# A decoder layer by hand-written engine streams: reordered waits in the front, and the expert bias added by row groups

## The chip, the cores and the metric

One core of a Trainium2 chip. The metric is the device time of one execution in microseconds (us); the kernel's time is the median of three runs. Five engines run their own instruction streams: PE (TensorE, matmuls), DVE (VectorE), ACT (ScalarE), POOL (GpSimd) and SP (SyncE, which here only issues DMAs). They meet at semaphores.

## The reference, cut to what matters

One layer for 512 prompt tokens and 8 sample tokens (batch rows of one token each, with a cache of the last 128 keys and values), width 1024, all float32:

```python
def layer_forward(h, ple, cache_k, cache_v, ...):
    z = rmsnorm(h, g_mix) @ w_in                      # 1024 -> 512+512+512+128+128
    u  = gelu(z[..., :512]);  va = layernorm(gelu(z[..., 512:1024]), ln_v_g, ln_v_b)
    q, k, vb = z[..., 1024:1536], z[..., 1536:1664], z[..., 1664:]
    ya = u * (tril(w_sp) @ va + b_sp)                 # per chunk of 128, 8 groups
    yb = sliding_window_attention(q, k, vb, sinks, alibi)   # 8 heads, 2 kv heads, window 128
    h = h + concat(rmsnorm(ya), rmsnorm(yb)) @ w_o
    h = h + moe(rmsnorm(h), ...)
    return h + sigmoid(rmsnorm(h) @ w_ple_gate) * (ple @ w_ple_proj), new_k, new_v, va

def moe(x, ...):                                      # top-4 of 32 experts
    logits = x @ w_router + b_router
    top_val, top_idx = top_k(logits, 4);  gates = softmax(top_val)
    # rows sorted by expert, padded to blocks of 128; per block:
    hid = xb @ w_gu[e] + b_gu[e]                      # 1024 -> 2048
    y   = clamped_swiglu(hid) @ w_dn[e] + b_dn[e]
    # out[token] += gate * y
```

For the sample tokens the keys and values are the 127 newest of the cached 128 rows and the new row.

## The kernel before

The program is one block with a stream for each engine, written out by hand in program order; semaphores (`wait_ge`, `then_inc`) tie the streams. Each engine executes its stream in order, so an instruction that waits holds all behind it on its engine. Tokens lie in five tiles: 0 to 3 are the prompt's 128 rows each, tile 4 (`NT`) the 8 sample rows. Every float32 product is split into a high and a low half: ACT writes the high half (`z_hi`, `mix_hi`, `hi`, `x_hi`), DVE the rest (`z_lo`, `mix_lo`, `lo`, `x_lo`), and PE does three products of 128x512 (hi hi, lo hi, hi lo; L78, in the expert loop L2308 and L2311).

The front (to about 275 us in the trace) does, tile by tile: norm of the tokens and transposes on PE (L1931); the input projection (`z`); attention and the spatial gating; their norms (`y_norm` L395, its squares and root `y_squares`, `y_root`), the turned normed rows (`y_turned` high, `y_low` low); the output projection `mixed` with `h_add` (L1594), which adds it to the token rows; the norm `h_norm` and its turned rows; the router (`route`, `choose` L510) and each token's place in its expert's block (`positions`, `place` L532). From the places POOL scatters token numbers into a slot table (`scatter` L863), and a matmul per tile (`first_rows` L2236) gives `idx_in`, the tokens of block 0. POOL then gathers their normed rows from DRAM (`xg<-hn_rows`), PE turns them (`turn_x` L2279), ACT and DVE split them (`x_hi`, `x_lo` L1725). DRAM holds the normed rows because SP stored them (`hn_rows<-hn` L731).

The expert loop has one block of 128 rows for each of the 32 experts (further blocks only if an expert has over 128 rows; `any_extra` and `n_extra` say whether, and each engine reads `n_extra` in `blocks()`). Weights come in pieces of 1 MB into eight slots (`w_slot`), eight for gate and up (L2308, L2311), four for down (L2329, L2334). The stream of block b on PE opens with the bias of gate and up: `ones_r` (128 x 128 ones) times `bias_sb`, of which two rows hold the high and low half of 2048 biases and 126 are zero (L2300). POOL fetches the bias, the next rows and their indices for the block ahead.

The window tiles `k_win` and `v_win` (128 partitions) take 127 cached rows by one DMA and the new row by another (L691, L692). `sample_sum(1)` adds the two partial sums of the sample tokens' second projection half, and ACT reads its result (`read(1, 4)`, L991) ahead of the exponentials of tile 0 (L1018). `scores(0)` is DVE's part of tile 0's attention scores (L1443 to L1456).

The code that the change touches, with the profile's line numbers:

## Time and profile before

| | |
|---|---|
| median of three runs | 1505.95 us (1503.68 to 1505.96) |
| the profiled execution | 1505.67 us, span 1504.3 us |
| PE busy | 1436.6 us, 96% of the span |
| DVE, ACT, POOL busy | 82%, 69%, 12% |
| DMA | 465.89 MB, 310 GB/s over the span |
| granted PE clock, mean | 0.98 |

The page lists each engine's busy share, the span in 40 slices, the queues, the costliest lines and the DMA issues. The trace can be asked for single stretches: a timeline gives each instruction's start, duration, source line and tiles, and in brackets how long its engine was idle before it and what released it. Consecutive rows of one line are merged (x4). A DMA instruction's row is its issue on the engine, not the transfer. The time of a loop is read from the engine that has no idle time in it.

### The profile page before, as it was taken

How to read it: one execution, taken by the hardware profiler on the slowest of the kernel's cores; microseconds unless marked ns; L12 is line 12 of the kernel's file. 1: busy time of each engine (PE TensorE's matmuls, PEld its weight loads, DVE VectorE, ACT ScalarE, POOL GpSimd, SP SyncE). 2: the span in 40 equal slices, each digit the busy share in tenths (PEclk: the TensorE clock that was granted, in tenths of full speed). 3: DMA queues.
4: the chain of work that ended last, by engine and by line, in shares of the span. 5: the costliest groups of instructions: out<-in, count | busy, mean ns of one | idle time of the engine just before them, and what ended most of it. 6: DMA issues, size and time to landing. Idle time of an engine off the chain costs nothing. (4 is left out here: it accounts for less than half of the span.)

```text
span 1504.3 us, 20978 instructions
## 1 busy us (share of the span) xinstructions
PE 1436.6 (96%) x6853; PEld 1183.0 (79%) x6853; DVE 1240.4 (82%) x1059; ACT 1041.2 (69%) x978; POOL 185.0 (12%) x238
## 2 busy tenths in 40 slices
PE   5989996799999999999999999999999999999996
PEld 5768774688888888888888888888888888888674
DVE  4337845899888988889999999988889888998876
ACT  5468612587777777777777777777777777777654
POOL 7000013201111111111111111111111111110000
PEclk8999997899999999999999999999999999999998
DMA  9013423799999999999999999999999999998631
GB/s 328 24 68 103 168 86 150 271 413 400 383 372 368 382 370 366 376 384 359 376 374 365 367 366 377 367 372 372 371 376 370 373 368 383 364 371 293 234 137 43
DMA packets 108536, 465.89 MB, mean 310 GB/s; under 512 B 19050, under 2 KB 24690, under 8 KB 75738
## 3 DMA queue, kind: packets, MB, share of 16 engines
q1 hardware_dynamic: 93482, 445.24, 78.0%
q0 software_dynamic: 14400, 18.94, 3.5%
q10 hardware_dynamic: 624, 1.31, 0.3%
q8 instruction: 18, 0.29, 0.1%
q14 instruction: 12, 0.10, 0.0%
HBM read 457.50 MB, written 24.96 MB: 321 GB/s over the span
## 5 line engine op out<-in xcount | busy, mean ns | idle before, releaser
L1719 DVE TENSOR_TENSOR pair_lo<-w_slot,pair_hi 128x2048 fp32r<-128x2048 f32 x384 | 870.8, 2291 | 112.0 <-ACT pair_hi L1186 112.0
L1186 ACT ACTIVATE pair_hi<-w_slot 128x2048 fp32r<-128x2048 f32 x384 | 737.1, 1922 | 244.9 <-PE bank L2311 175.3
L2308 PE MATMUL bank<-pair_hi,xg_hi 128*128 128x512 f32 x1024 | 274.7, 390 | 0.0
L2308 PE MATMUL bank<-pair_hi,xg_lo 128*128 128x512 f32 x1024 | 274.0, 389 | 0.0
L2311 PE MATMUL bank<-pair_lo,xg_hi 128*128 128x512 f32 x1024 | 273.8, 389 | 0.0
L2308 PEld LDWEIGHTS bank<-pair_hi,xg_hi 128*128 128x128 f32 x1024 | 192.8, 188 | 40.7
L2308 PEld LDWEIGHTS bank<-pair_hi,xg_lo 128*128 128x128 f32 x1024 | 192.3, 188 | 40.6
L2311 PEld LDWEIGHTS bank<-pair_lo,xg_hi 128*128 128x128 f32 x1024 | 192.2, 188 | 39.9
L2329 PE MATMUL bank<-pair_hi,aT_hi 128*128 128x512 f32 x496 | 135.6, 395 | 0.0
L2334 PE MATMUL bank<-pair_lo,aT_hi 128*128 128x512 f32 x496 | 132.8, 390 | 0.0
L2329 PE MATMUL bank<-pair_hi,aT_lo 128*128 128x512 f32 x496 | 132.6, 389 | 0.0
L2329 PEld LDWEIGHTS bank<-pair_hi,aT_lo 128*128 128x128 f32 x496 | 93.1, 188 | 19.5
L2334 PEld LDWEIGHTS bank<-pair_lo,aT_hi 128*128 128x128 f32 x496 | 93.1, 188 | 19.3
L2329 PEld LDWEIGHTS bank<-pair_hi,aT_hi 128*128 128x128 f32 x496 | 90.8, 188 | 17.2
L78 PE MATMUL bank<-half_hi,xT_hi 128*128 128x512 f32 (+1 forms) x176 | 71.1, 404 | 5.1 <-DVE half_lo L273 3.4
L908 POOL DMA_INDIRECT xg<-hn_rows,idx_in x32 | 35.5, 1110 | 295.2 <-PE bank L2279 282.7
L78 PE MATMUL bank<-half_lo,xT_hi 128*128 128x512 f32 (+1 forms) x176 | 68.0, 387 | 0.0
L78 PE MATMUL bank<-half_hi,xT_lo 128*128 128x512 f32 (+1 forms) x176 | 67.8, 385 | 0.0
L925 POOL DMA_INDIRECT expert_rows<-y_sb,idx_out x32 | 41.6, 1301 | 208.1 <-DMA idx_out<-slot_table 111.4
L1207 ACT ACTIVATE gate_sb<-bank 128x512 f32<-128x512 f32 x64 | 34.8, 596 | 35.0 <-PE bank L2311 35.0
L915 POOL DMA_DIRECT2D bias_sb<-bias_rows x31 | 19.1, 617 | 283.5 <-issue 243.3
L920 POOL DMA_DIRECT2D idx_out<-slot_table x32 | 17.9, 560 | 224.1 <-DMA xg<-hn_rows,idx_in 204.5
(350 smaller groups left out, 1491.0 us busy)
## 6 DMA issues: line engine op xcount, KB each, us to landing
w_slot<-in_w_gu SPq DMA_DIRECT2D x256, 1024.0 KB, 7.1
w_slot<-in_w_dn SPq DMA_DIRECT2D x128, 1024.0 KB, 7.1
raw<-in_w_in SPq DMA_DIRECT2D x3, 2048.0 KB, 22.9
y_in<-expert_rows SPq DMA_DIRECT2D x3, 2048.0 KB, 11.0
raw<-in_w_o SPq DMA_DIRECT2D x2, 2048.0 KB, 8.6
raw<-in_w_ple_gate SPq DMA_DIRECT2D x2, 2048.0 KB, 11.9
uq<-in_x_prompt SPq DMA_DIRECT2D x4, 512.0 KB, 7.7
x_rows<-in_x_prompt SPq DMA_DIRECT2D x4, 512.0 KB, 5.8
```

Source lines behind the costliest of these rows:

```text
L78: last = nc.tensor.matmul(out, a(cx), b[:, cw, 0:cols], start=start and i == 0 and j == 0, stop=stop and i == len(chunks) - 1 and j == 2)
L908: pool.indirect_dma_start(xg[:], None, hn_rows, bass.IndirectOffsetOnAxis(idx_in[:, 0:1], 0), bounds_check=last_token, oob_is_err=False).t ...
L915: pool.dma_start(bias_sb[0:2, :].rearrange("s (q n) -> s q n", q=NQ).bitcast(F32), bias_rows[:, :, e, :]).then_inc(bias_landed, 16)
L920: pool.dma_start(idx_out[:], slot_table[bass.ds(b * P, P), :] if not isinstance(b, int) else slot_table[b * P:(b + 1) * P, :]).then_inc(id ...
L925: pool.indirect_dma_start(expert_rows, bass.IndirectOffsetOnAxis(idx_out[:, 1:2], 0), y_sb[:], None, bounds_check=last_row, oob_is_err=Fal ...
L1186: nc.scalar.activation(pair_hi[pair(b, k)][:], w_slot[k + down][:], ACT.Copy).then_inc(hi_ready, 1)
L1207: nc.scalar.activation(gate_sb[:, p * CB:(p + 1) * CB], bank[:, p, :], ACT.Gelu_apprx_sigmoid).then_inc(gate_ready, 1)
L1719: mine(nc.vector.tensor_tensor(pair_lo[pair(b, k)][:], w_slot[k + down][:], pair_hi[pair(b, k)][:].bitcast(F32), ALU.subtract), lo_ready)
L2308: nc.tensor.matmul(bank[:, n, :], x[:, c, :], w_hi[:, n * CB:(n + 1) * CB], start=False, stop=False)
L2311: last = nc.tensor.matmul(bank[:, n, :], xg_hi[:, c, :], w_lo[:, n * CB:(n + 1) * CB], start=False, stop=c == KC - 1)
L2329: nc.tensor.matmul(bank[:, first_bank + s, :], a[:, 2 * j + i, :], w_hi[:, i * D + s * CB:i * D + (s + 1) * CB], start=j == 0 and i == 0 a ...
L2334: last = nc.tensor.matmul(bank[:, first_bank + s, :], aT[0][:, 2 * j + i, :], w_lo[:, i * D + s * CB:i * D + (s + 1) * CB], start=False, s ...
```

## The change

Nine edits, all in one kernel:

1. The window tiles take 126 cached rows by one DMA, the 127th by a second, the new row by a third.
2. On DVE `scores(0)` stands before `sample_sum(1)`.
3. `z_hi(0)` and `z_lo(0)` stand behind tile 1's turned rows, not tile 2's.
4. `y_norm(2)` moves behind `mix_lo(2)`; `y_norm(4)`, `y_low(4)`, ACT's `y_turned(4)` move ahead of `h_add(0, 0)`, `h_add(0, 1)`, `h_root(0)`.
5. The sample tile's residual rows lie on partitions 32 to 39, so that `h_add` adds in two instructions.
6. SP stores the last tile's normed rows ahead of four weight loads.
7. On POOL the scatter of tile 3 moves behind the gather, and the bias ahead of it; ACT clears `bias_sb` behind `hi(0, 0)`.
8. Four of the five `first_rows` matmuls stand before `positions(4)`, the counts of each expert (`counts`) behind the fifth; the reads of `n_extra` move behind `turn_x(0)`, `x_hi(0)`, `x_lo(0)`, and `lo(0, 0)`, `lo(0, 1)` ahead of the gates.
9. The bias tile is 128 x 512: each group of 32 partitions holds one quarter of the 2048 biases in two rows, and four matmuls of 32 rows write four banks. Two DMAs fetch it.

```diff
-    x_res = [x_rows[t % NT][0:ROWS[t], :] for t in range(TILES)]
+    x_res = [x_rows[t][:] for t in range(NT)] + [x_rows[0][32:32 + NS, :]]
...
-    bias_sb = scratch("bias_sb", [P, 2 * D], F32R)
+    bias_sb = scratch("bias_sb", [P, CB], F32R)
+    o += (2 * D - CB) * 4
@@ sync
-                sp.dma_start(win[0:P - 1], cache[0, :, 1:P].rearrange("b s k d -> s b (k d)")).then_inc(win_landed, 16)
+                for rows in (slice(0, P - 2), slice(P - 2, P - 1)):
+                    sp.dma_start(win[rows], cache[0, :, rows.start + 1:rows.stop + 1].rearrange("b s k d -> s b (k d)")).then_inc(win_landed, 16)
...
-                if t == NT:
-                    expert0(range(4, 8))
                 sp.wait_ge(hn_ready, t + 1)
                 sp.dma_start(rows_of(hn_rows, t), hn[t % 2][0:ROWS[t], :]).then_inc(hn_stored[t % 2], 16)
+            expert0(range(4, 8))
@@ gpsimd
-            for t in range(NT):
+            for t in range(NT - 1):
                 pool.wait_ge(slots_ready, t + 1)
                 scatter(t, slot_i)
+            pool.wait_ge(bias_clear, 1)
+            for part in range(2):
+                pool.dma_start(bias_sb[part:P:32, :].bitcast(F32), bias_rows[part, :, 0, :]).then_inc(bias_landed, 16)
...
-            pool.wait_ge(slots_ready, TILES)
-            scatter(NT, slot_i)
-            pool.wait_ge(bias_clear, 1)
-            pool.dma_start(bias_sb[0:2, :].rearrange("s (q n) -> s q n", q=NQ).bitcast(F32),
-                           bias_rows[:, :, 0, :]).then_inc(bias_landed, 16)
+            for t in (NT - 1, NT):
+                pool.wait_ge(slots_ready, t + 1)
+                scatter(t, slot_i)
@@ scalar
-                if t == 2:
+                if t == 1:
                     z_hi(act, 0)
...
+            y_turned(NT)
             h_root(0)
-            y_turned(NT)
...
             act.wait_ge(mix_done, 2 * TILES)
+            hi(0, 0)
             act.wait_ge(h_stored, 16 * TILES)
...
-            nc.scalar.activation(bias_sb[:].rearrange("p (n c) -> p n c", c=P), ident[:].unsqueeze(1).to_broadcast([P, 2 * D // P, P]),
+            nc.scalar.activation(bias_sb[:].rearrange("p (n c) -> p n c", c=P), ident[:].unsqueeze(1).to_broadcast([P, CB // P, P]),
                                  ACT.Copy, scale=0.0).then_inc(bias_clear, 1)
-            hi(0, 0)
             hi(0, 1)
-            x_hi(0)
             hi(0, 2)
             hi(0, 3)
+            x_hi(0)
+            act.wait_ge(extra_known, 1)
+            nb = blocks(act)
@@ vector
+            scores(0)
             sample_sum(1)
-            scores(0)
...
-            for t in range(NT - 1):
+            for t in range(NT - 2):
                 y_norm(dve, mine, t)
...
             y_low(0)
             mix_lo(dve, 2)
+            y_norm(dve, mine, NT - 2)
...
-                    mine(nc.vector.tensor_copy(uq[0:R, t, cols], bank[32:32 + R, mix_bank(w, t), :]))
+                    mine(nc.vector.tensor_tensor(uq[0:R, t, cols], bank[32:32 + R, mix_bank(w, t), :], x_res[t][:, cols], ALU.add))
                     mine.settle()
-                    mine(nc.vector.tensor_tensor(uq[0:R, t, cols], bank[0:R, mix_bank(w, t), :], uq[0:R, t, cols], ALU.add))
-                    mine.settle()
-                    mine(nc.vector.tensor_tensor(uq[0:R, t, cols], uq[0:R, t, cols], x_res[t][:, cols], ALU.add), h_ready)
+                    mine(nc.vector.tensor_tensor(uq[0:R, t, cols], bank[0:R, mix_bank(w, t), :], uq[0:R, t, cols], ALU.add), h_ready)
...
+            y_norm(dve, mine, NT)
             h_add(0, 0)
             y_low(3)
-            y_norm(dve, mine, NT)
...
+            y_low(NT)
             h_add(0, 1)
             h_norm(0)
-            y_low(NT)
...
+            lo(0, 0)
+            lo(0, 1)
             mine.settle()
             mine(nc.vector.tensor_tensor(gates[:], top[:, :, 0:TOPK], top[:, :, 0:1].to_broadcast([P, TILES, TOPK]),
                                          ALU.subtract), gate_in)
@@ tensor
+            first_rows(range(NT))
             positions(NT)
-            first_rows()
-
-            pe.wait_ge(extra_known, 1)
-            nb = blocks(pe)
+            first_rows(range(NT, TILES))
+            counts()
...
                 for n in range(4):
-                    nc.tensor.matmul(bank[:, n, :], ones_r[:], bias_sb[:, n * CB:(n + 1) * CB], start=True, stop=False)
+                    rows = slice(32 * n, 32 * n + 32)
+                    nc.tensor.matmul(bank[:, n, :], ones_r[rows, :], bias_sb[rows, :], start=True, stop=False)
...
             turn_x(0)
+            pe.wait_ge(extra_known, 1)
+            nb = blocks(pe)
             gate_up(0)
```

What the moves make of the streams at three places follows, before and after, with the semaphores that a row waits for.

DVE at the start of attention, before (`uq` holds the sum of the sample tokens, `probs_115` tile 0's scores, `half_lo_58` a projection half):

```order
L1402 COPY uq<-bank 8x4x64 [waits z_done,alibi_ready,consts_landed]
L1402 COPY uq<-bank 8x4x64
L1404 TENSOR_TENSOR uq<-uq,bank 8x4x64 [waits dve_step]
L1404 TENSOR_TENSOR uq<-uq,bank 8x4x64
L1443 SCALAR_TENSOR_TENSOR probs_115<-bank,alibi 128x4x128 [waits score_done,zs_ready]
L1448 TENSOR_REDUCE stats_118<-probs_115 128x4 [waits score_read]
L1452 TENSOR_TENSOR stats_118<-stats_118,sink_b 128x4 [waits dve_step]
L1454 TENSOR_SCALAR stats_118<-stats_118 128x4 [waits dve_step]
L1456 TENSOR_TENSOR stats_118<-sink_b,stats_118 128x4 [waits dve_step]
L273 TENSOR_TENSOR half_lo_58<-raw_49,half_hi_55 128x2048 [waits z_done,p_hi,raw_landed_0]
```

and after:

```order
L1446 SCALAR_TENSOR_TENSOR probs_115<-bank,alibi 128x4x128 [waits score_done,alibi_ready,consts_landed]
L1451 TENSOR_REDUCE stats_118<-probs_115 128x4 [waits score_read]
L1455 TENSOR_TENSOR stats_118<-stats_118,sink_b 128x4 [waits dve_step]
L1457 TENSOR_SCALAR stats_118<-stats_118 128x4 [waits dve_step]
L1459 TENSOR_TENSOR stats_118<-sink_b,stats_118 128x4 [waits dve_step]
L1405 COPY uq<-bank 8x4x64 [waits z_done]
L1405 COPY uq<-bank 8x4x64
L1407 TENSOR_TENSOR uq<-uq,bank 8x4x64 [waits dve_step]
L1407 TENSOR_TENSOR uq<-uq,bank 8x4x64
L273 TENSOR_TENSOR half_lo_58<-raw_49,half_hi_55 128x2048 [waits p_hi,z_done,raw_landed_0,zs_ready]
```

The four rows of `sample_sum(1)` now stand behind the five of `scores(0)`, and so does all that ScalarE does behind reading that sum.

SP and POOL at the end of the front, before. SP first (`hn_174` is the last tile's normed rows, `w_slot` the weights of expert 0):

```order
L731 DMA hn_rows<-hn_175 128x1024 [waits hn_ready]
L725 DMA h_rows<-uq 8x1024 [waits h_ready]
L717 DMA w_slot_95<-in_w_gu 128x2048
L717 DMA w_slot_96<-in_w_gu 128x2048
L717 DMA w_slot_97<-in_w_gu 128x2048
L717 DMA w_slot_98<-in_w_gu 128x2048
L731 DMA hn_rows<-hn_174 8x1024 [waits hn_ready]
L598 TENSOR_LOAD n_extra [waits extra_known]
```

and after:

```order
L733 DMA hn_rows<-hn_175 128x1024 [waits hn_ready]
L729 DMA h_rows<-uq 8x1024 [waits h_ready]
L733 DMA hn_rows<-hn_174 8x1024 [waits hn_ready]
L721 DMA w_slot_95<-in_w_gu 128x2048
L721 DMA w_slot_96<-in_w_gu 128x2048
L721 DMA w_slot_97<-in_w_gu 128x2048
L721 DMA w_slot_98<-in_w_gu 128x2048
L601 TENSOR_LOAD n_extra [waits extra_known]
```

POOL at the same place, before (a tile's scatter is a row and the x3 below it; the first two rows here are tile 3's):

```order
L867 DMA slot_table<-token_place,slot_i 6400x2 [waits slots_ready]
L867 DMA slot_table<-token_place,slot_i 6400x2 x3
L881 DMA xg<-hn_rows,idx_in 128x1024 [waits hn_stored_1,xg_clear,hn_stored_0]
L867 DMA slot_table<-token_place,slot_i 6400x2 [waits slots_ready]
L867 DMA slot_table<-token_place,slot_i 6400x2 x3
L886 DMA bias_sb<-bias_rows 2x4x512 [waits bias_clear]
```

and after:

```order
L879 DMA bias_sb<-bias_rows 4x512 [waits bias_clear]
L879 DMA bias_sb<-bias_rows 4x512
L887 DMA xg<-hn_rows,idx_in 128x1024 [waits hn_stored_1,xg_clear,hn_stored_0]
L870 DMA slot_table<-token_place,slot_i 6400x2 [waits slots_ready]
L870 DMA slot_table<-token_place,slot_i 6400x2 x3
L870 DMA slot_table<-token_place,slot_i 6400x2 [waits slots_ready]
L870 DMA slot_table<-token_place,slot_i 6400x2 x3
```

The store of the normed rows moved ahead of four loads on SP; on POOL the bias moved ahead of the gather and a tile's scatters behind it.

PE at the same place, before (the bank of L2230 to L2234 holds positions and counts, that of L2240 the first rows):

```order
L2230 MATMUL bank<-chosen_sum,ones 8x32 [waits chosen_ready,place_read]
L2231 MATMUL bank<-chosen,before 8x32
L2233 MATMUL bank<-chosen_sum,ones 128x32
L2234 MATMUL bank<-chosen,ones 128x32
L2240 MATMUL bank<-token_from,in_first 128x1 [waits place_read] x5
L598 TENSOR_LOAD n_extra [waits extra_known]
L598 ISA x2
L2279 MATMUL bank<-ident,xg 128x128 [waits xg_landed,ones_ready]
L2279 MATMUL bank<-ident,xg 128x128 x7
L2300 MATMUL bank<-bias_sb,ones_r 128x512 [waits bias_landed]
L2300 MATMUL bank<-bias_sb,ones_r 128x512 x3
L2308 MATMUL bank<-pair_hi_103,xg_hi 128x512 [waits hi_ready,xg_lo_ready,xg_hi_ready]
```

and after (the same rows are L2232, L2233, L2245, L2246 and L2239):

```order
L2239 MATMUL bank<-token_from,in_first 128x1 [waits place_read] x4
L2232 MATMUL bank<-chosen_sum,ones 8x32 [waits chosen_ready,place_read]
L2233 MATMUL bank<-chosen,before 8x32
L2239 MATMUL bank<-token_from,in_first 128x1 [waits place_read]
L2245 MATMUL bank<-chosen_sum,ones 128x32
L2246 MATMUL bank<-chosen,ones 128x32
L2282 MATMUL bank<-ident,xg 128x128 [waits xg_landed,ones_ready]
L2282 MATMUL bank<-ident,xg 128x128 x7
L601 TENSOR_LOAD n_extra [waits extra_known]
L601 ISA x2
L2304 MATMUL bank<-bias_sb,ones_r 128x512 [waits bias_landed]
L2304 MATMUL bank<-bias_sb,ones_r 128x512 x3
```

Four of the five first-row matmuls moved ahead of the positions of the last tile, the counts behind the fifth, and the read of `n_extra` behind the transposes of the gathered rows.

## Rows read from the trace of the kernel before

**Rows 1.** Windows: busy (count) PE, PEld, DVE, ACT, POOL; then clock, DMA share, GB/s.

```profile
80.00:100.00 20.00, 15.18 (x72) 12.37 (x71) 6.31 (x18) 10.73 (x25) 0.00 (x0) 0.85 0.34 120
...
300.00:400.00 100.00, 100.00 (x466) 83.33 (x466) 93.28 (x58) 78.69 (x58) 10.67 (x13) 1.00 1.00 404
400.00:1400.00 1000.00, 998.25 (x4631) 830.59 (x4630) 899.88 (x566) 756.65 (x564) 113.19 (x138) 1.00 0.97 368
```

**Rows 2.** TensorE's waits to 300 us: total, times, longest.

```profile
PE bank L78 <- DVE xT_lo L1574: 1.7, 1, 1.7
```

**Rows 3.** Timeline of SP's queue, 40 to 95 us: start, duration, line, operation.

```profile
44.46 22.83 SPq L692 DMA_DIRECT2D k_win<-k_nat  x1
...
67.80 23.31 SPq L692 DMA_DIRECT2D v_win<-v_nat  x1
```

**Rows 4.** Page, part 6: DMA issues, KB each, median us to landing.

```profile
xg<-hn_rows,idx_in POOLq DMA_INDIRECT x33, 7.5
...
out<-k_win SPq DMA_DIRECT2D x1, 512.0 KB, 9.4
```

**Rows 5.** Timeline of TensorE, 90 to 101 us.

```profile
95.31 1.12 PE L2030 MATMUL bank<-ident,k_win 128*128 128x128 f32 x4 [4.82 <-DMA v_win<-v_nat]
```

**Rows 6.** Timeline, 73 to 76 us, ScalarE and VectorE.

```profile
73.47 1.28 ACT L1018 ACT_TABLE_LOAD   x1 [1.67 <-DVE uq L1404]
...
75.25 0.16 DVE L1456 TENSOR_TENSOR stats<-sink_b,stats 128x4 f32<-128x4 f32 x1
```

**Rows 7.** Timeline of SP's queue, 240 to 264 us.

```profile
245.69 2.21 SPq L717 DMA_DIRECT2D w_slot<-in_w_gu  x4
248.26 0.29 SPq L731 DMA_DIRECT2D hn_rows<-hn  x1
```

**Rows 8.** Timeline of POOL, 236 to 274 us.

```profile
259.48 1.05 POOL L881 DMA_INDIRECT xg<-hn_rows,idx_in  x1 [4.04 <-DMA hn_rows<-hn]
```

**Rows 9.** Timeline of VectorE, 250 to 303 us.

```profile
256.48 0.16 DVE L545 TENSOR_SCALAR idx_in<-bank 128x1 int32<-128x1 f32 x1 [2.78 <-PE bank L2240]
...
263.92 4.49 DVE L1719 TENSOR_TENSOR pair_lo<-w_slot,pair_hi 128x2048 fp32r<-128x2048 f32 x2 [3.41 <-ACT pair_hi L1186]
...
269.53 4.49 DVE L1719 TENSOR_TENSOR pair_lo<-w_slot,pair_hi 128x2048 fp32r<-128x2048 f32 x2
...
279.04 2.29 DVE L1719 TENSOR_TENSOR pair_lo<-w_slot,pair_hi 128x2048 fp32r<-128x2048 f32 x1 [1.56 <-ACT pair_hi L1186]
...
288.10 4.48 DVE L1719 TENSOR_TENSOR pair_lo<-w_slot,pair_hi 128x2048 fp32r<-128x2048 f32 x2
```

**Rows 10.** Timeline of TensorE, 250 to 303 us.

```profile
263.73 1.94 PE L2279 MATMUL bank<-ident,xg 128*128 128x128 f32 x8 [7.29 <-DMA xg<-hn_rows,idx_in]
271.51 2.07 PE L2300 MATMUL bank<-bias_sb,ones_r 128*128 128x512 f32 x4 [5.84 <-DMA bias_sb<-bias_rows]
273.38 1.80 PE L2308 MATMUL bank<-pair_hi,xg_hi 128*128 128x512 f32 x4
...
292.25 1.07 PE L2311 MATMUL bank<-pair_lo,xg_hi 128*128 128x512 f32 x4
```

**Rows 11.** The same stretch, the start of block 1.

```profile
300.69 1.17 PE L2300 MATMUL bank<-bias_sb,ones_r 128*128 128x512 f32 x4
301.70 1.08 PE L2308 MATMUL bank<-pair_hi,xg_hi 128*128 128x512 f32 x4
```

**Rows 12.** Timeline of TensorE, 101.5 to 104 us.

```profile
102.09 1.13 PE L1987 MATMUL bank<-kT,qT 64*128 64x256 f32 x8
103.16 0.50 PE L78 MATMUL bank<-half_hi,xT_hi 128*128 128x512 f32 x1
103.49 0.40 PE L78 MATMUL bank<-half_lo,xT_hi 128*128 128x512 f32 x1
```

**Rows 13.** Lines L2149 and L2300: shortest/median/longest ns, first and last start.

```profile
L2149 PE MATMUL bank<-va,wspT x16: 379/379/435, 157.5 to 160.8; 128*128 128x256 f32 x16
...
L2300 PE MATMUL bank<-bias_sb,ones_r x128: 389/397/792, 271.5 to 1362.4; 128*128 128x512 f32 x128
```

48 lines of the change are left out of this document (23 added, 25 removed).

## The prediction

> **What bounds the kernel now.** I read the busy time by stretches first, then TensorE's waits up to 300 us, then the neighbourhood of each wait on the other engines. From 300 us to the tail TensorE is busy without a gap: 100.00 of 100 us and 998.25 of 1000 us, at the full clock (1.00 granted, the 2.4 GHz level), with VectorE at 90% and the DMA engines at 0.97 to 1.00 of their time [rows 1]. So the expert loop is TensorE's own instruction stream, and there an edit counts only if it shortens that stream. In the first 300 us (the front) TensorE waits, and what ends late there moves all that follows. Four of these waits belong to this change: 4.82 us at 95.31 for the value window [rows 5], 1.7 us for VectorE's low halves [rows 2], 7.29 us at 263.73 for the gathered rows and 5.84 us at 271.51 for the bias [rows 10].
>
> **The window loads, 127 rows to 126 and one.** The load of 127 rows holds SP's queue: the one-row DMA behind it took 22.83 us to issue for keys, and 23.31 us for values [rows 3], though the same window of 128 rows later leaves in 9.4 us [rows 4]. So values land at about 95 us, and TensorE waits 4.82 us [rows 5]. Its clock is then at the lower level for a while: the granted mean of 80 to 100 us is 0.85, so 0.15 x 20 = 3.0 us are lost [rows 1]. If 126 rows go like 128, keys land some 10 us after 44 and values before 80, and both losses go: -7.8. If 126 go like 127: 0. I take -7.8, since a load of nearly the same size does 9.4. The Trainium skill ("DMA: Bandwidth & Descriptors", section "Why a DMA increments its semaphore by 16 and not by 1") says that a transfer is spread over the largest number up to 16 that divides its slowest dimension, hence 1 for 127 and 14 for 126; that agrees with the issue times, and by it the term is -7.8 too.
>
> **scores(0) ahead of sample_sum(1).** This one costs. ScalarE's exponentials of tile 0 stand behind its read of sample_sum(1), and their table load, 1.28 us at 73.47, was released by the last instruction of that sum [rows 6]. The five VectorE instructions of scores(0) that now come first end at 75.25 + 0.16 = 75.41 [rows 6], so the sum ends 2.0 us later, the table load ends at 76.8 instead of 74.75, and the exponentials, which before could not begin until 75.41, begin 1.3 later. TensorE waits for them already: +1.3 (bounds 0 and +2.0).
>
> **Orders of the norms.** y_norm(2) behind mix_lo(2) lets y_low(0) start earlier; the 1.7 us wait on xT_lo [rows 2] shrinks by less than half, since the transposes and ScalarE's copy of that tile, which the low half follows, stay where they are: -0.7 (bounds 0, -1.7). z_hi(0), z_lo(0) after tile 1 bring the first half forward, but its second half follows the same four instructions, and y_turned(3..4), y_low(4) against h_root(0), h_add(0, 1) exchange one wait for another of like size: 0 for both (bounds -1.2 and +3.0, what the lower clock cost near 95 us, if a longer gap lowers it once).
>
> **The end of the front.** Before, the last tile's normed rows are stored at 248.26, behind four loads of 1 MB issued from 245.69 [rows 7]; the gather waits for it until 259.48 [rows 8] and lands at 263.73 [rows 10]: 4.2 us. With the store ahead of the loads, the last thing the gather needs is idx_in, at 256.48 [rows 9]. That comes earlier too: the last tile's sum has two instructions instead of three, and four of the five matmuls of the first-row sum are issued ahead of positions(4) and the counts behind it, so of the 2.78 us wait about 2 go. So idx_in comes at 253.8 and the gather at 254.7. It now runs beside the loads: 4.2 us would give 259, the 7.5 us of the loop's gathers [rows 4] 262.2. ones_r is the other condition of turn_x(0): lo(0, 0) and lo(0, 1), 4.49 together [rows 9], now stand ahead of it, and with the gates' chain it comes at about 261.4. I take turn_x(0) at 262, from 263.73: -1.7. Then xg_lo no longer has those 4.49 us ahead of it: it ends at about 266.4 instead of 269.53 [rows 9]. The bias (cleared behind hi(0, 0), once the stores have landed) has its two DMAs ahead of the gather, so it lands no later than the gathered rows: the 5.84 us wait goes, and what is late next is xg_lo: the first product starts at 266.5 instead of 273.38 [rows 10], -6.9, and part of that is given back. VectorE's list from there is the old one: lo(0, 2) now starts at 267.5 (I allow 1 us for the read of n_extra that stands there now) instead of 269.53, and the 1.56 us that it waited at 279.04 go, as ScalarE follows TensorE. lo(0, 6), the first half of the row at 288.10, so ends 3.6 earlier, at 286.8; its products began at 292.25 [rows 9, 10] and want it at 285.35. TensorE waits 1.5 there: -6.9 + 1.5 = -5.4. Bounds: -3 (the gather lands at 265) and -7.5 (nothing given back). POOL's scatters of tiles 3 and 4 stand behind the gather now, ahead of the fetch for block 1; one tile's scatters stood there before, and TensorE had no wait for that fetch. I cost it at 0; each us by which the fetch came late would be one of TensorE's.
>
> **The bias by row groups.** Before, each of 32 blocks begins with four matmuls of 128 rows and 512 columns: 301.70 - 300.69 = 1.01 us [rows 11]; 31 of these sets lie in the loop with nothing beside them. Now four matmuls of 32 rows use four row groups and four banks. Only attention shows row groups: eight matmuls of 64 rows and 256 columns, in two groups, from 102.09 to 103.16: 1.07 us [rows 12]. Full-height ones of that width take (160.8 - 157.5) / 15 = 0.22 each [rows 13], so eight in series would be 1.76, and four pairs 0.88. They run side by side, with 0.19 left for the change of shape behind them; the product that follows is 0.50 long, 0.1 longer than the next [rows 12]. The entry into the row groups is not in these rows; I take 0.17, a little under the exit (bounds 0 and 0.3). Four groups at once: one pass, 1.01 / 4 = 0.25, with 0.19 + 0.1 + 0.17 = 0.46 for the switch there and back, is 0.71, a gain of 0.30 a block: 31 x -0.30 = -9.3. Bounds: one pass and no switch cost at all, -0.76 x 31 = -24 (with a third of the switch left, 0.40, it is -0.61 x 31 = -19); the four in series with the whole switch, +0.46 x 31 = +14. The Trainium skill ("TensorEngine Tiling (Array Packing)", Key Properties) says that a change of tiling mode drains the engine, which speaks against the change; the 0.46 us above is what the trace shows of it. The rest of the loop must keep up for the gain to stay: blocks are (1362.4 - 300.7) / 30 = 35.4 us apart [rows 13], so 0.3 us less is 0.9% more traffic than 368 GB/s, and 300 to 400 us ran at 404 [rows 1]; POOL's second bias DMA falls into its long waits.
>
> **Sum.** -7.8 + 1.3 - 0.7 - 5.4 = -12.6 in the front, -9.3 in the loop: -21.9. The profiled run took 1505.67 (span 1504.3 and 1.4 around it), 0.3 under the median of 1505.95: 1505.67 - 21.9 = 1483.8, on the median's footing 1484.
>
> **Rivals.**
> - A small switch cost in the row groups: 1505.9 - 12.6 - 19 = 1474. For it: the two groups of attention run side by side. Against: the 1.07 us, not 0.88. The Trainium skill ("TensorE: Matmul & The Clock Gate", Part 3, packing) gives four row groups of this size as 3.07 times as fast; by that 1.01 would become 0.33, -0.68 x 31 = -21, and the time 1472.
> - The row groups save nothing: the drain eats the gain (1505.9 - 12.6 = 1493), or the four run in series with one switch (+14, 1507.3). For it: only two groups are seen side by side. Against: the pairs.
> - 126 rows stay on one engine, so that the window's part does not do what it says: TensorE waits as before and the 1.3 of the exponentials is absorbed in that wait: 1484 + 6.5 = 1490.5. For it: 22.83 us at 127 rows and no row of 126. Against: 9.4 us at 128.
> - Slower: each matmul of a new row group waits until the one before it has drained. Then four passes of 0.25 with about 0.24 around every one, the larger part of a switch, make 1.01 into about 1.95, +0.94 x 31 = +29, 1505.9 - 12.6 + 29 = 1522. It decides from 12.6 / 31 = 0.41 us lost a block. For it: a change of groups was never seen four ways. Against: pairs that alternate groups, four times in 1.07 us.
>
> **How the numbers follow.** The forecast, with its terms inside their bounds, 0.52 (own range 1476 to 1490); small switch cost 0.13; nothing saved 0.18, of which 0.05 in series; one engine 0.09; slower 0.06; what is left, 0.02, to slips in the front. 1473 to 1498 leaves out the series, the slower case and a few hundredths of the small switch cost: about 0.15. A measurement of this kernel can tell 0.2% (3 us) from no change. Faster: all but the series and the slower case, 0.89; same 0.05; slower 0.06.
>
> **What would show it.** Right: no wait of TensorE near 95 us and a granted clock near 1.00 from 80 to 100; the table load near 75.5 and a longer wait at tile 0's probabilities, about 2.9; the hn store ahead of four loads on SP; the first product near 260 and a wait of 1 to 2 us on lo(0, 6) (in the new kernel's times about 7 earlier than above); blocks 35.1 us apart; the four bias matmuls starting together. Wrong: blocks at 35.4 or more, bias matmuls 0.25 apart, or one-row window DMAs that still take 20 us to issue.

## The result, and the profile after

The changed kernel took 1495.75 us (median of eleven runs, 1490.65 to 1501.39), the kernel before 1505.54 in its eleven: ratio 0.9937, 95% interval 0.9919 to 0.9956. By the ratio that is 9.5 us faster. The forecast was 21.9 us faster, to 1484. The profiled execution of the changed kernel has a span of 1492.5 us, 11.8 under that of before.

The eleven runs of the changed kernel go with their mean granted clock: the three fastest, 1490.65 to 1490.84 us, have 0.983 and 0.984, the two slowest, 1500.31 and 1501.39, 0.976 and 0.975. So a good part of what follows is about stretches in which TensorE's granted clock is 0.50, the 1.2 GHz level ("the lower clock" below), instead of 1.00.

Where the time went is read by setting the same instruction of both traces side by side; TensorE's lead is how much earlier than in the trace of before it starts the same instruction. The window first; SP's queue and TensorE at the window's transposes, after:

```profile
45.84 0.66 SPq L696 DMA_DIRECT2D k_win<-k_nat  x1
...
66.80 0.64 SPq L696 DMA_DIRECT2D v_win<-v_nat  x1
```

```profile
91.92 0.61 PE L2032 MATMUL bank<-ident,k_win 128*128 128x128 f32 x4
```

The one-row loads issue in 0.66 and 0.64 us instead of 22.83 and 23.31 [rows 3], the wait of 4.82 us [rows 5] is gone, and the four transposes run at the full clock (0.61 us, 1.12 before). TensorE was 1.6 late ahead of these transposes, comes to them 3.4 us earlier and, from 103 us of the trace before, is 6.0 ahead: this part gave 7.6.

Ahead of that, ScalarE's table load after, and TensorE's wait for tile 0's probabilities, before and after:

```profile
75.80 1.28 ACT L1022 ACT_TABLE_LOAD   x1 [3.56 <-DVE uq L1407]
```

```profile
77.24 0.66 PE L2004 MATMUL bank<-ident,probs 128*128 128x128 f32 x4 [1.57 <-ACT stats L1020]
```

```profile
78.89 0.66 PE L2006 MATMUL bank<-ident,probs 128*128 128x128 f32 x4 [2.78 <-ACT stats L1024]
```

The table load stands 2.3 us later than in [rows 6], and the wait is 1.2 longer. TensorE is 1.65 late behind it; the other 0.45 were lost ahead of it, in the first projection. Then the middle of the front, from the turn of tile 0's attention rows (L2167 before, L2169 after) to that of its normed rows `hn`. TensorE before:

```profile
168.02 1.09 PE L2167 MATMUL bank<-ident,uq 128*128 128x128 f32 x8 [0.40 <-DVE uq L402]
...
196.28 1.07 PE L2205 MATMUL bank<-ident,hn 128*128 128x128 f32 x8 [1.79 <-DVE sT L1574]
...
197.41 0.40 PE L78 MATMUL bank<-half_lo,xT_hi 128*128 128x512 f32 x1
```

and after:

```profile
162.04 1.09 PE L2169 MATMUL bank<-ident,uq 128*128 128x128 f32 x8 [0.40 <-DVE uq L402]
...
165.72 0.47 PE L78 MATMUL bank<-half_hi,xT_hi 128*128 128x512 f32 x1 [1.06 <-DVE xT_lo L1577]
...
176.59 1.06 PE L2169 MATMUL bank<-ident,uq 128*128 128x128 f32 x8 [1.54 <-DVE xT_lo L1577]
...
184.62 0.66 PE L2169 MATMUL bank<-ident,uq 8*128 8x8 f32 x8 [1.48 <-DVE uq L402]
...
191.67 1.97 PE L2207 MATMUL bank<-ident,hn 128*128 128x128 f32 x8 [3.43 <-DVE hn L1616]
...
193.86 0.63 PE L78 MATMUL bank<-half_lo,xT_hi 128*128 128x512 f32 x1
```

VectorE at the same place, before and after:

```profile
194.65 1.28 DVE L1614 SCALAR_TENSOR_TENSOR hn<-uq,h_stat,gain_m 128x1024 f32<-128x1024 f32 x1
```

```profile
164.28 1.29 DVE L1577 TENSOR_TENSOR xT_lo<-bank,xT_hi 128x512 fp32r<-128x512 f32 x2 [0.78 <-ACT xT_hi L1148]
166.15 2.29 DVE L331 TENSOR_TENSOR half_lo<-raw,half_hi 128x2048 fp32r<-128x2048 f32 x1 [0.58 <-ACT half_hi L326]
...
168.56 1.42 DVE L402 SCALAR_TENSOR_TENSOR uq<-uq,stat,gain_o 128x512 f32<-128x512 f32 x2
...
190.33 1.28 DVE L1616 SCALAR_TENSOR_TENSOR hn<-uq,h_stat,gain_m 128x1024 f32<-128x1024 f32 x1
```

Here part of the gain is lost, in two steps. VectorE comes to y_low(0) earlier (164.28), and TensorE's wait on xT_lo shrinks from 1.7 [rows 2] to 1.06. But VectorE now stands idle for 0.78 and 0.58 us, for ScalarE's halves, and still has y_norm(2) (168.56) to do, so all behind is later: from the first turn to tile 0's `hn` it is 194.65 - 168.02 = 26.63 us before and 190.33 - 162.04 = 28.29 after. TensorE waits 3.43 us at that turn instead of 1.79. Then, from 191.7 to 197.3, the granted clock is 0.50 (1.00 before, from 196.3 to 201.6), and a product takes 0.63 us instead of 0.40. TensorE's lead was 6.0 at 168 us of the trace before and 8.2 at 177 (where that trace has a stretch of lower clock of its own); it is 4.6 at the turn of `hn` and 2.0 eight us behind it.

The end of the front, POOL, VectorE and TensorE after:

```profile
252.69 5.40 POOL L887 DMA_INDIRECT xg<-hn_rows,idx_in  x1 [1.93 <-DVE idx_in L545]
```

```profile
251.68 0.16 DVE L545 TENSOR_SCALAR idx_in<-bank 128x1 int32<-128x1 f32 x1 [0.67 <-PE bank L2239]
...
252.66 4.47 DVE L1653 TENSOR_TENSOR pair_lo<-w_slot,pair_hi 128x2048 fp32r<-128x2048 f32 x2
```

```profile
261.11 1.94 PE L2282 MATMUL bank<-ident,xg 128*128 128x128 f32 x8 [8.33 <-DMA xg<-hn_rows,idx_in]
...
265.59 2.04 PE L2312 MATMUL bank<-pair_hi,xg_hi 128*128 128x512 f32 x4 [1.81 <-issue]
267.43 1.83 PE L2312 MATMUL bank<-pair_hi,xg_lo 128*128 128x512 f32 x4
...
293.07 1.94 PE L2293 MATMUL bank<-ident,acts 128*128 128x128 f32 x8 [2.95 <-DVE xg_lo L1727]
...
295.67 2.08 PE L2312 MATMUL bank<-pair_hi,xg_hi 128*128 128x512 f32 x4
297.54 1.91 PE L2312 MATMUL bank<-pair_hi,xg_lo 128*128 128x512 f32 x4
```

idx_in is 4.8 us earlier than in [rows 9] and the gather starts 6.8 earlier than in [rows 8], but its row on POOL is 5.40 us long instead of 1.05 and TensorE turns the rows only 2.6 earlier. The bias wait of 5.84 [rows 10] is gone, and the first product is 7.8 earlier, 5.1 of it won behind the last tile's turn. At the end of block 0 the lead is 6.8 (293.07, before 299.87): the first products, earlier than before, run longer at the lower clock. At the wait of 2.95 us there, the same before the change,

```profile
299.87 1.06 PE L2290 MATMUL bank<-ident,acts 128*128 128x128 f32 x8 [2.95 <-DVE xg_lo L1725]
```

comes a difference that no edit aimed at: before, the work behind it ran at the full clock [rows 11], granted 1.00 from 299.9 to 306; now the granted clock is 0.50 from 293.0 to 299.7, the transposes take 1.94, and two groups of four products 2.08 and 1.91 instead of 1.08. By the start of block 2 (332.21, before 336.04) 3.8 us are left.

In the loop, the start of a block, before and after:

```profile
689.24 0.71 PE L2290 MATMUL bank<-ident,acts 128*128 128x128 f32 x5
689.71 1.17 PE L2300 MATMUL bank<-bias_sb,ones_r 128*128 128x512 f32 x4
690.72 0.62 PE L2308 MATMUL bank<-pair_hi,xg_hi 128*128 128x512 f32 x2
```

```profile
682.73 0.71 PE L2293 MATMUL bank<-ident,acts 128*128 128x128 f32 x5
683.36 0.51 PE L2304 MATMUL bank<-bias_sb,ones_r 32*128 32x512 f32 x4
683.80 0.74 PE L2312 MATMUL bank<-pair_hi,xg_hi 128*128 128x512 f32 x2
```

Four matmuls of 32 rows are a single row of 0.51 us, and their starts lie within 0.01 us, where the four before were 0.23 apart: they run together. From the start of the fifth-last transpose to that of the first product it is 690.72 - 689.24 = 1.48 us before and 683.80 - 682.73 = 1.07 after, -0.41; but the first two products take 0.74 from the first's start to the second's end, 0.62 before, +0.12. By the mean of the 29 blocks from block 2 on, it is 0.57 less from the first bias matmul to the first product, 0.17 more on entry, 0.13 more for the first two products and 0.02 more for the other 94: -0.25 a block. Blocks are (1350.7 - 332.2) / 29 = 35.12 us apart instead of 35.37, so 30 x -0.25 = -7.5 in the loop.

### The profile page after: what moved, and what is told of

The parts are those of the page before. It is cut to its first block and busy times, and to the rows that moved or that the text cites. A ratio compares the mean times of both kernels' runs of the same rounds, so it can differ in the third digit from the quotient of the medians.

```text
span 1492.5 us, 21068 instructions
## 1 busy us (share of the span) xinstructions
PE 1431.3 (96%) x6853; PEld 1168.9 (78%) x6853; DVE 1239.4 (83%) x1057; ACT 1040.1 (70%) x978; POOL 205.3 (14%) x270
## 5 line engine op out<-in xcount | busy, mean ns | idle before, releaser
L2312 PE MATMUL bank<-pair_hi,xg_hi 128*128 128x512 f32 x1024 | 280.1, 396 | 1.8 <-issue 1.8
L920 POOL DMA_DIRECT2D bias_sb<-bias_rows x62 | 35.8, 582 | 281.3 <-issue 214.4
```

Source lines behind the costliest of these rows:

```text
L920: pool.dma_start(bias_sb[part:P:32, :].bitcast(F32), bias_rows[part, :, e, :]).then_inc(bias_landed, 16)
L2312: nc.tensor.matmul(bank[:, n, :], x[:, c, :], w_hi[:, n * CB:(n + 1) * CB], start=False, stop=False)
```

## The experiments

Each was timed in rounds against the kernel before; a ratio is to that, with its 95% interval. The changed kernel's is 0.9937 (0.9919 to 0.9956); differences from it are of the ratios, times 1505.5. Each kernel has one kept trace, sixteen in all.

**The old order of norms.** The changed kernel with y_norm(2), y_norm(4), y_low(4) and y_turned(4) where they were.

```diff
-            y_turned(NT)
             h_root(0)
+            y_turned(NT)
...
-            for t in range(NT - 2):
+            for t in range(NT - 1):
                 y_norm(dve, mine, t)
...
-            y_norm(dve, mine, NT - 2)
             sample_sum(3)
...
-            y_norm(dve, mine, NT)
             h_add(0, 0)
             y_low(3)
+            y_norm(dve, mine, NT)
...
-            y_low(NT)
             h_add(0, 1)
             h_norm(0)
+            y_low(NT)
```

> The changed kernel with its norms in the old order (y_norm(2), y_norm(4), y_low(4), y_turned(4) where they were), all else as changed. Theory A (what was forecast at -0.7 and 0 costs some 4 us, because VectorE's and ScalarE's extra work stands ahead of what TensorE waits for, and its longer wait at the first turned normed rows, 3.4 us, is followed by the low clock): that wait is back at about 1.8 us, tile 0's turn at 189 to 190 us, the time 3 to 5 us under the changed kernel, about 1491, 0.990 of before. Rival B (the loss comes at the end of the front alone, and what is late before it is absorbed there): the turn moves, but the first expert product stays at 265 to 266 us and the time at about 1495, 0.9937 of before.

0.9898 (0.9885 to 0.9911), 1490.17 us: 5.9 us under the changed kernel, with intervals that do not meet. TensorE and VectorE at the same place:

```profile
161.66 1.09 PE L2168 MATMUL bank<-ident,uq 128*128 128x128 f32 x8 [0.40 <-DVE uq L402]
...
189.06 0.63 PE L78 MATMUL bank<-mix_hi,xT_lo 128*128 128x512 f32 x1
189.93 1.06 PE L2206 MATMUL bank<-ident,hn 128*128 128x128 f32 x8 [0.24 <-DVE sT L1577]
...
191.06 0.39 PE L78 MATMUL bank<-half_lo,xT_hi 128*128 128x512 f32 x1
```

```profile
188.30 1.29 DVE L1615 SCALAR_TENSOR_TENSOR hn<-uq,h_stat,gain_m 128x1024 f32<-128x1024 f32 x1
```

VectorE's chain is back at 188.30 - 161.66 = 26.64 us. TensorE turns the normed rows 1.74 us earlier (0.4 of it from before the first turn), the wait is 0.24, and the products behind it take 0.39 instead of 0.63. The lower clock fell into the products ahead (0.63), where it only used up the wait; that is why the wait is not the 1.8 that was expected. Theory A holds, with a gain above its 3 to 5 us, and rival B falls: the first expert product comes at 261.4.

Whether the clock falls behind this turn can be counted. Six traces have both orders as changed: in four (the changed kernel, the sum first, the loads held, z_hi(0) behind tile 2) TensorE is at the lower clock behind the turn and takes 1.6 to 2.7 us longer for the same work, in two (the wait filled, lo(0, 0) behind ones_r) the lower clock fell ahead of it. In the other ten traces, all with tile 4's order as it was, it reaches behind the turn for 0.3 us at most.

**Tile 4's order alone undone**, y_norm(2) as changed.

```diff
-            y_turned(NT)
             h_root(0)
+            y_turned(NT)
...
-            y_norm(dve, mine, NT)
             h_add(0, 0)
             y_low(3)
+            y_norm(dve, mine, NT)
...
-            y_low(NT)
             h_add(0, 1)
             h_norm(0)
+            y_low(NT)
```

> The changed kernel with only tile 4's order undone (y_turned(4), y_norm(4), y_low(4) where they were); y_norm(2) stays behind mix_lo(2). It splits the 5.9 us that both together gave. If tile 4's order is all of it: turned normed rows at 190 us with a wait of 0.2 to 2 us, time 0.990 of before. If y_norm(2), which delays sample_sum(3), y_low(1) and with them ScalarE's turned rows of tiles 2 and 3, is half of it or more: the wait of 1.5 us at tile 3's turn stays, the time 0.992 to 0.9935.

0.9911 (0.9894 to 0.9929). TensorE and VectorE:

```profile
164.72 1.09 PE L2169 MATMUL bank<-ident,uq 128*128 128x128 f32 x8 [0.40 <-DVE uq L402]
...
189.11 0.66 PE L2169 MATMUL bank<-ident,uq 8*128 8x8 f32 x8 [3.28 <-DVE uq L402]
...
194.51 1.06 PE L2207 MATMUL bank<-ident,hn 128*128 128x128 f32 x8 [0.23 <-DVE sT L1577]
```

```profile
192.88 1.28 DVE L1616 SCALAR_TENSOR_TENSOR hn<-uq,h_stat,gain_m 128x1024 f32<-128x1024 f32 x1
```

VectorE's chain to `hn` is 192.88 - 164.72 = 28.16 us, and the wait of 1.5 at tile 3's turn stays (1.56). So y_norm(2) made 1.53 of the 1.66 us by which that chain grew, and tile 4's order 0.13. What tile 4's order did is an exchange of waits: 3.28 at tile 4's turn and 0.23 at tile 0's `hn` here, 1.48 and 3.43 in the changed kernel. Here the lower clock falls into the twelve products between the two turns, where TensorE would have waited anyway; in the changed kernel's trace it falls behind the second and costs 2.6 us. By the time, tile 4's order is about 3.9 of the 5.9, but the interval overlaps both that of the run before and the changed kernel's, so the time does not split them.

**The sum first.**

```diff
-            scores(0)
             sample_sum(1)
+            scores(0)
```

> The changed kernel with sample_sum(1) ahead of scores(0) again. If the forecast +1.3 was right: tile 0's probabilities are turned at 77.3 to 77.7 us instead of 78.89, TensorE waits 1.4 to 1.6 there instead of 2.78, and everything to 160 us is 1.3 to 1.7 us earlier; the time about 1494, 0.993 of before. Rival: the sum's place sets something else later (the low half that follows, or the second tile's scores), and the gain is gone by 100 us.

0.9924 (0.9911 to 0.9937), 1494.23 us: 2.0 less, with intervals that overlap. Tile 0's probabilities are turned at 77.92, a little later than expected, with a wait of 1.5 us, as expected. In this trace the lower clock came at 112 to 116 us, where it had not been in the changed kernel's, and took that lead back. The wait itself is the clearer sign: it is 2.78 to 2.81 us in all seven traces with scores(0) first and 1.54 to 1.58 in the nine others, so the order costs 1.2. Behind the longer wait the granted clock fell to 0.50 in five of the seven traces, behind the shorter one in one of nine.

**The row groups alone**, on the kernel before: the tile, its clearing and the two fetches as in the change, and

```diff
-                    nc.tensor.matmul(bank[:, n, :], ones_r[:], bias_sb[:, n * CB:(n + 1) * CB], start=True, stop=False)
+                    rows = slice(32 * n, 32 * n + 32)
+                    nc.tensor.matmul(bank[:, n, :], ones_r[rows, :], bias_sb[rows, :], start=True, stop=False)
```

> The kernel before with the bias by row groups alone (tile of 128 x 512, two DMAs, four matmuls of 32 rows). From the changed kernel's blocks, 35.12 us apart against 35.37: 30 or 31 x -0.25 = -7.5 to -7.8, so about 1498, 0.995 of before, if the two DMAs per block cost nothing. Rival: the row groups' gain in the changed kernel is really a gain of the reordered front (which way its clock or its queues stand when the loop begins), then blocks stay at 35.37 here and the time at 1505.

0.9958 (0.9945 to 0.9971), 1499.71 us: -6.3, blocks 35.11 us apart. The row groups are worth their -7.5 in the loop without any of the rest, and the rival falls; the second DMA per block costs nothing that shows there. Ahead of the loop this trace waits 6.98 us for the bias (5.84 before), and the lower clock falls at the start of block 1.

**The window alone**, on the kernel before (and 96 for 64 in the three waits on `win_landed`).

```diff
-                sp.dma_start(win[0:P - 1], cache[0, :, 1:P]...
+                for rows in (slice(0, P - 2), slice(P - 2, P - 1)):
+                    sp.dma_start(win[rows], cache[0, :, rows.start + 1:rows.stop + 1]...
```

> The kernel before with the cached rows loaded as 126 and one, nothing else. Forecast -7.8 for this part (4.8 of wait and 3.0 of low clock); in the changed kernel TensorE was 6.0 ahead at 101 us, after a loss of 1.65 at 77. So 6.0 + 1.65 = 7.6 ahead at 101 us here, and the time 1498 to 1499, 0.995 of before, if nothing later takes it back. Rival (a wait that ends later absorbs part of it, since ScalarE and VectorE are not earlier by as much): the time 1501 to 1503.

0.996 (0.9946 to 0.9974), 1499.65 us: -6.0. TensorE is 7.1 ahead at 103 us, though a stretch of lower clock at 78 to 81 us has cost it 1.5: from 0.4 late to 7.1 ahead the window gave 7.6, as in the changed kernel. Another at 112 takes 1.2 back. The time lies between the 1498 to 1499 expected and the rival's 1501 to 1503.

**The end of the front alone**, on the kernel before: edits 5 to 8 of the list of the change, with the full-height bias. Its core:

```diff
-                if t == NT:
-                    expert0(range(4, 8))
...
+            expert0(range(4, 8))
...
+            first_rows(range(NT))
             positions(NT)
-            first_rows()
+            first_rows(range(NT, TILES))
+            counts()
...
+            lo(0, 0)
+            lo(0, 1)
             mine.settle()
```

> The kernel before with the end of the front alone: the last tile's sum in two instructions, its normed rows stored ahead of the loads, POOL's order, four first-row matmuls ahead, the reads of n_extra behind, lo(0, 0) and lo(0, 1) ahead of the gates. Window, norms, sums and the full-height bias as before. If the remainder is right: the first product some 5 us earlier, at 268.5, and the time 1500 to 1501, 0.9965 of before. Rival (what the reordering wins at the first product is given back, to the gather that stands 4 us behind VectorE's lo and to the low clock after the waits): 1503 to 1505, 0.9985 to 1.0.

0.9969 (0.9958 to 0.9979), 1501.54 us: -4.7. The first product starts at 267.69 (-5.7), and the gather is as long as in the changed kernel:

```profile
254.49 5.40 POOL L885 DMA_INDIRECT xg<-hn_rows,idx_in  x1 [1.20 <-DVE idx_in L545]
```

**The loads held behind the gather.**

```diff
+            sp.wait_ge(xg_landed, 16)
             expert0(range(4, 8))
```

> The changed kernel with expert 0's last four weight loads held until the first gather has landed. In the changed kernel idx_in is 4.8 us earlier than before and the gather is issued 6.8 us earlier, yet its rows land only 2.6 us earlier (TensorE at 261.11 instead of 263.73): 8.4 us from issue to TensorE instead of 4.2. Theory A (the gather's 128 rows stand behind and beside the 4 MB of loads that the earlier store now lets go at the same time): here it takes about 4.2 again, TensorE turns the rows at 257, VectorE's ones_ready at 259 becomes the condition, so turn_x(0) at 259 and the first product at 263.5 instead of 265.59, -2 us. Rival B (the gather is slow because POOL needs 5.4 us for its descriptors): 261 as before, and the time unchanged, about 1495; a third outcome is slower, if weights 4 to 7 now come late for the products of pieces 4 to 7.

0.9968 (0.9956 to 0.998): 4.7 slower than the changed kernel, by intervals that just touch, and theory A of this run falls. The gather's row is again 5.40 us and the rows come no sooner after it, 8.6 us from issue to TensorE, without any load beside it (the DMA engines' share is 0.00 from 256 to 260 us). The time is that of the third outcome, but what was late is the gather for block 1:

```profile
296.10 1.11 PE L2283 MATMUL bank<-ident,xg 128*128 128x128 f32 x4 [4.03 <-DMA xg<-hn_rows,idx_in]
```

**lo(0, 0) and lo(0, 1) behind ones_r**, where they were before.

```diff
-            lo(0, 0)
-            lo(0, 1)
             mine.settle()
...
             mine(nc.vector.memset(ones_r[:].bitcast(F32), 1.0), ones_ready)
+            lo(0, 0)
+            lo(0, 1)
             x_lo(0)
```

> The changed kernel with lo(0, 0) and lo(0, 1) back behind ones_r, where they stood before the change; everything else as changed. In the changed kernel and in both runs with the loads held, the gather's row on POOL is 5.40 us long instead of 1.05 and ends 1.0 us after VectorE's two lo instructions, which begin within 0.1 us of it. Theory D (POOL cannot write the gather's descriptors while VectorE runs a lo, whose two inputs both lie in SBUF): the row is 1.0 to 1.1 us here, TensorE turns the rows at 257 to 258 instead of 261.1, the first product starts at 261.5 to 262.5 instead of 265.6, the time 3 to 4 us under the changed kernel, about 1492, 0.991 of before. Rival (the gather is long for its own sake, or for the loads): 261.1 as before, and lo(0, 0), lo(0, 1) now late for the products: 0 to 2 us slower than the changed kernel.

POOL and VectorE in that run:

```profile
252.35 1.08 POOL L887 DMA_INDIRECT xg<-hn_rows,idx_in  x1 [1.93 <-DVE idx_in L545]
253.74 1.05 POOL L870 DMA_INDIRECT slot_table<-token_place,slot_i  x1 [0.30 <-issue]
255.09 4.38 POOL L870 DMA_INDIRECT slot_table<-token_place,slot_i  x1 [0.30 <-issue]
```

```profile
254.18 4.41 DVE L1653 TENSOR_TENSOR pair_lo<-w_slot,pair_hi 128x2048 fp32r<-128x2048 f32 x2
```

The gather is 1.08 us long, and the scatter that now meets the two lo is 4.38 long and ends 0.9 us after them: whichever of POOL's indexed DMAs starts under this pair ends behind it. Elsewhere one lo is enough. A scatter of the changed kernel's trace ends at 268.43, 0.74 us after the first lo of a pair and while the second runs:

```profile
266.02 2.41 POOL L870 DMA_INDIRECT slot_table<-token_place,slot_i  x1 [0.30 <-issue]
```

```profile
265.40 4.48 DVE L1653 TENSOR_TENSOR pair_lo<-w_slot,pair_hi 128x2048 fp32r<-128x2048 f32 x2
```

Over the sixteen traces, 431 of POOL's indexed DMAs start under a lo: 416 end 0.7 to 1.0 us after that lo, the 13 beside lo(0, 0) and lo(0, 1) after the second, and two before its end; the 860 that meet no lo are 0.86 to 1.17 us long. So theory D holds in what it says of time; which part of POOL's work is held, and why the first pair holds it to its end, is not shown. The Trainium skill ("SBUF — State Buffer", section "Who interferes with whom") says that a VectorE instruction with two SBUF inputs contends with a GpSimd instruction that reads SBUF, and these rows agree, if the reading of an indexed DMA's indices from SBUF is one. The same section says that a `tensor_tensor` was not seen to stall a DMA, where here two of them held an indexed one for 4.3 us: the measurement decides.

The gain in time is not shown: 0.9928 (0.9906 to 0.995) against 0.9937. The rows are turned 1.4 us sooner after idx_in than in the changed kernel, not 4: from the end of the gather's row to TensorE it is now 6.0 us, where it was 3.2 before the change and 3.0 in the changed kernel. The DMA engines are at 0.87 to 1.01 of their time until 258 us in this run, so the loads beside it are the cause that is left, but a run with both edits at once was not made.

**The wait in block 0 filled.**

```diff
             turn_x(1)
+            for i in range(24):
+                nc.tensor.transpose(bank[:, 4, (i % 4) * P:(i % 4 + 1) * P], ident[:], ident[:])
             turn_acts(0)
```

> The changed kernel with 24 more transposes of the identity into a bank that nothing reads, issued behind the turned rows of block 1, where TensorE waits 2.95 us: they only fill the wait (24 x 0.109 = 2.6 us). Theory A (the low clock of the first 4 us of block 1, products 1.9 us a group of four instead of 0.9, follows from the idle stretch): the clock stays up, block 1's first two groups take 0.9 each, block 2 starts 2 to 2.5 us earlier, about 1493, 0.992 of before. Rival C (the clock falls there for another reason, such as the load before it): products still at 1.9, time unchanged or up to 0.3 us longer.

0.9908 (0.9888 to 0.9928), 1491.69 us: 4.4 us under the changed kernel, with intervals that overlap. TensorE at the start of block 1:

```profile
290.99 2.78 PE L2350 MATMUL bank<-ident 128*128 128x128 f32 x24
294.10 1.06 PE L2293 MATMUL bank<-ident,acts 128*128 128x128 f32 x8 [0.33 <-issue]
...
295.53 1.19 PE L2312 MATMUL bank<-pair_hi,xg_hi 128*128 128x512 f32 x4
296.56 1.07 PE L2312 MATMUL bank<-pair_hi,xg_lo 128*128 128x512 f32 x4
```

The transposes take 1.06 instead of 1.94, and block 2 starts 35.06 after block 1 instead of 37.27; from the first product of block 0 it is 64.3 us instead of 66.6, so the filling gives back 2.3. One trace could be chance, since the kernel before has the same wait and the full clock. But of the ten traces with these 2.95 us idle, eight have the lower clock behind them, and of the four in which the filling closes the wait (this one and three of the runs below) none has. Theory A of this run holds in that sense: left idle, the wait is mostly followed by the lower clock, and useless work in its place keeps the clock up.

**Three of these together**: the diffs of the old order of norms, of the sum first and of the filled wait.

> The changed kernel with the old order of norms, sample_sum(1) first, and the 24 filling transposes in block 0. If the three gains of the earlier runs add (5.9, about 1.3, about 2 us of clock): 1495.7 - 9 = 1486 to 1487, 0.987 of before. If the low-clock stretches merely move (one that is avoided at one wait comes at the next): no better than 1489 to 1490, 0.990.

0.9873 (0.9859 to 0.9888), 1487.51 us: 19.1 under the kernel before and 9.6 under the changed one, close to the 0.987 expected if the gains add. By its ratio this is the fastest version found; two of the runs below are not told apart from it.

**That with the loads held and 24 transposes ahead of turn_x(0).**

```diff
+            for i in range(24):
+                nc.tensor.transpose(bank[:, 4, (i % 4) * P:(i % 4 + 1) * P], ident[:], ident[:])
             pe.wait_ge(ones_ready, 1)
             turn_x(0)
...
+            sp.wait_ge(xg_landed, 16)
             expert0(range(4, 8))
```

> As the kernel of the run before it in this list, with the weight loads held behind the gather and 24 filling transposes ahead of turn_x(0), where TensorE waits 8 us. If contention holds the gather back: 2 us less; if the filled wait keeps the clock up: turned rows and the first two groups of products take 1.0, 0.9 and 0.9 us instead of 1.94, 2.04 and 1.83, another 2.9 less: 1482, 0.984 of before. If both rivals hold: 1486 to 1487.

0.9904 (0.9889 to 0.9918): 4.7 slower than the three together, as the held loads alone were than the changed kernel. The filling ended 4.5 us before the rows came, and what follows is at the lower clock all the same:

```profile
249.95 4.29 PE L2344 MATMUL bank<-ident 128*128 128x128 f32 x24
258.76 1.94 PE L2282 MATMUL bank<-ident,xg 128*128 128x128 f32 x8 [4.51 <-DMA xg<-hn_rows,idx_in]
```

**The three together, with lo(0, 0), lo(0, 1) behind ones_r**, by the diff shown for that.

> The kernel with old norms, old sum and 24 filling transposes, which took 0.987 of before, with lo(0, 0) and lo(0, 1) behind ones_r as well. Theory D: 3 to 4 us less, 1483 to 1484, 0.985. Rival: 0.987 or a little over.

0.9878 (0.986 to 0.9896): not told apart from the three together (0.9859 to 0.9888), so no gain shows.

**That with 20 transposes ahead of turn_x(0)**: `range(20)` for `range(24)` in the diff above.

> As the one before it, with 20 filling transposes behind the counts, where TensorE waits for the gathered rows (4 us by theory D). Those 20 take 2.2 us at the full clock, 4.3 at the lower. If the idle stretch alone keeps the clock low afterwards: the eight transposes and first eight products of block 0 at full clock, 2 to 2.9 us less, 1481, 0.983. In the earlier run with 24 of them the clock was low all the same after 4.5 us more of waiting; if that is not the reason, no gain, 0.985.

0.9889 (0.987 to 0.9907): no gain shows. 3.43 us of idleness were left behind the filling, and the transposes took 1.94 again.

**z_hi(0), z_lo(0) behind tile 2 again.**

```diff
-                if t == 1:
+                if t == 2:
                     z_hi(act, 0)
...
-                if t == 1:
+                if t == 2:
                     z_lo(dve, 0)
```

> The changed kernel with z_hi(0) and z_lo(0) behind tile 2's turned rows again. In the changed kernel the first product came 1.13 us earlier, but a wait of 0.86 us opened at its second half, and after that TensorE was 0.2 us late. If the edit is worth nothing: 0.9937 of before, within 0.1%. If splitting one wait into two keeps the low clock on longer: 0.5 to 1 us less here.

0.9918 (0.9902 to 0.9934): 2.9 us under the changed kernel by the ratios, with intervals that overlap. In the trace tile 0's probabilities are turned at 78.02, 0.9 us earlier than in the changed kernel's; but the six traces with the changed order up to there have this turn anywhere from 77.41 to 79.90. So what the edit costs, if anything, is open.

## Why the prediction was wrong, point by point

The step that failed is the one on the orders of the norms. It put y_norm(2) at -0.7 (bounds 0 and -1.7), and said that y_turned(3..4), y_low(4) against h_root(0), h_add(0, 1) "exchange one wait for another of like size: 0 for both (bounds -1.2 and +3.0 ...)". Taken back together, these edits give 5.9 us, so the sum was 6.6 off here; in the changed kernel's trace the lead falls by 4.0 from the first turn to the products behind the second. Two things were wrong in it.
- y_norm(2): the forecast looked at the one wait that shrinks, and this did shrink by 0.7. It put nothing for what stands behind on VectorE: the engine came too early for ScalarE's halves, stood idle for 1.36 us, and its chain to tile 0's `hn` grew by 1.53. The sign was wrong.
- Tile 4: waits were exchanged, as it said, with 0.13 us more on VectorE. But TensorE's wait at `hn` grew from 1.79 to 3.43, and behind it the lower clock cost 2.6 us in that trace, and 1.6 to 2.7 in four of six. The bound of +3.0 was there for this; the term was put at 0.

A second term was put at nothing: the clock behind the first product. Forecast was that 1.5 us of the gain there go back, on lo(0, 6). That wait did not come, but the lead fell from 7.8 to 3.8: 1.0 at the first products and 3.0 behind the wait in block 0, which filling that wait gives back for the larger part.

By the changed kernel's trace, 10.2 us of the forecast are missing: 4.7 in the orders of the norms, 2.5 behind the first product, 1.4 in the loop, 1.1 ahead of the first product and 0.5 in the first projection.

The other terms:
- Window, -7.8 forecast: right, 7.6 in two traces; the time shows -6.0 (interval of some 2 us to each side).
- sample_sum, +1.3: the wait is 1.2 longer; 2.0 by the time, which alone would not show it. Right.
- Row groups, -9.3: -7.5 in the loop, -6.3 by the time. The four do run as one pass (0.25 and 0.19 forecast, 0.44 measured from the first of them to the product); the entry was sized rightly too (0.17), the products behind take 0.15 longer where 0.1 was put. That makes -0.25 a block instead of -0.30. One mis-sized term, right mechanism.
- End of the front, -5.4: -4.7 by itself. The sum came out, but not by its steps. TensorE arrived there 2.7 us ahead, so by the forecast the rows were to be turned at 262 - 2.7 = 259.3 and the first product to start at 266.5 - 2.7 = 263.8; they were turned at 261.1, and it started at 265.6. VectorE's lo held POOL for 4.3 us, and without that the rows come 1.4 sooner. That the 1.5 us wait on lo(0, 6) did not come made up for it, in the run of this part alone.

The parts run alone give -6.0 - 6.3 - 4.7 = -17.0, those that cost, taken back, 5.9 + 2.0 = +7.9, together -9.1; measured were -9.5. Each of the five has an interval of some 1.5 to 3.5 us to each side, so that they agree within 0.4 is luck; with the 2.9 of z_hi(0), which no run settles, it would be -6.2. Of the rivals none was right: the row groups save time, the load of 126 rows no longer holds the queue, and the four bias matmuls do not wait for one another. That the measured time lies near the 1493 of the rival in which the row groups save nothing is chance. That the lower clock moves from wait to wait was priced only once, at +3.0.

## What to carry to other kernels

An edit that moves work on an engine that another waits for is costed along the whole chain to what is waited for: what then stands ahead of it, and where the engine itself will now wait, not by the one wait that the edit shortens. A wait of TensorE costs its length and then, when the clock falls behind it, some 1.5 to 3 us more in these traces, so of two orders with the same waits in sum, the one is better that leaves work behind which TensorE must wait anyway; filling an unavoidable wait to its end with work that nothing reads can pay. An indexed DMA from POOL that starts beside a VectorE instruction reading two operands from SBUF ended, in this kernel, 0.7 to 1.0 us after that instruction, so one that the critical path needs should be issued ahead of it. Where the clock plays a part, one trace against one trace misleads: count over all that are kept.
